# Value weights, late modulation rows and the first low parts: three edits in the front of an eight-core layer kernel

**Trace summary.** How to read it: one execution, slowest core, us unless ns; L and a number is a source line. 1 busy time by engine, 2 the same in 40 slices (tenths; PEclk the granted TensorE clock), 3 DMA queues, 4 the chain that set the end, 5 groups by cost and what they waited for, 6 DMA issues and landing times. The chain is left out here.

```text
span 927.4 us, 16830 instructions; the slowest of 8 cores (915.9 to 927.4 us)
## 1 busy us (share of the span) xinstructions
PE 672.3 (72%) x6718; PEld 403.5 (44%) x6718; DVE 507.6 (55%) x1063; ACT 259.5 (28%) x599; POOL 356.3 (38%) x366
## 2 busy tenths in 40 slices
PE   2588997785999965888888888777740755756655
PEld 2356884462464423666676776543330211111111
DVE  1546879535823679566656565425359533344433
ACT  2633332112212676233333232322410210111101
POOL 1203655300110027555544443320006878777620
PEclk7789998887987987799988876858875899799988
DMA  7965655547011530400000000019609899999991
GB/s 227 314 209 173 208 174 183 166 129 244 6 58 48 187 110 10 173 2 3 1 2 2 2 1 2 2 56 334 224 14 292 262 328 325 329 330 324 340 326 55
DMA packets 38910, 143.07 MB, mean 154 GB/s; under 512 B 6520, under 2 KB 8056, under 8 KB 35904
## 3 DMA queue, kind: packets, MB, share of 16 engines
q1 hardware_dynamic: 20416, 75.11, 25.2%
q0 software_dynamic: 18432, 67.12, 22.1%
HBM read 141.95 MB, written 0.26 MB: 153 GB/s over the span
## 5 line engine op out<-in xcount | busy, mean ns | idle before, releaser
L2760 PE MATMUL ps_y<-v_rows,weighted_token_of 128*64 128x512 f32 x256 | 129.2, 638 | 102.7 <-DMA v_rows<-in_v,slot_expert 58.2
L2715 DVE SCALAR_TENSOR_TENSOR u_rows<-u_rows,h_rows 128x1024 f32<-128x1024 f32 x64 | 77.7, 1224 | 105.3 <-DMA u_rows<-in_u,slot_expert 89.2
L2760 PEld LDWEIGHTS ps_y<-v_rows,weighted_token_of 128*64 128x64 f32 x256 | 32.5, 143 | 198.9 <-issue 156.2
L1154 POOL TENSOR_TENSOR lm<-lt,rwkv_masks 128x256 f32<-128x256 f32 x85 | 61.6, 731 | 116.2 <-PE ps_rs L1245 63.2
L2706 POOL DMA_INDIRECT u_rows<-in_u,slot_expert x64 | 63.8, 996 | 93.8 <-DVE slot_expert L2648 68.8
L2706 POOL DMA_INDIRECT v_rows<-in_v,slot_expert x64 | 81.5, 1274 | 34.5 <-PE ps_y L2760 22.1
L1201 ACT ACTIVATE xd<-ps_rs 128x256 f32<-128x256 f32 x85 | 32.6, 383 | 101.3 <-PE ps_rs L1245 84.8
L302 POOL TENSOR_TENSOR win_lo<-win_ring,win_hi 128x1024 fp32r<-128x1024 f32 x9 | 21.4, 2379 | 93.9 <-ACT win_hi L345 93.9
L1245 PE MATMUL ps_rs<-xd,td 64*64 64x64 f32 x1088 | 50.6, 239 | 8.7 <-DVE td L1492 3.4
L1245 PE MATMUL ps_rs<-ti,lm 64*64 64x64 f32 x1088 | 50.0, 242 | 8.2 <-DVEq L1491 3.4
L1487 DVE TENSOR_TENSOR ti<-ti,ps_rs 128x256 f32<-128x256 f32 x68 | 27.7, 407 | 45.1 <-PE ps_rs L1245 44.3
(11 more groups left out here) (474 smaller groups left out, 1459.5 us busy)
## 6 DMA issues: line engine op xcount, KB each, us to landing
wide<-in_w_wide SPq DMA_DIRECT2D x8, 2048.0 KB, 14.5
vM<-in_ada_rows SPq DMA_DIRECT2D x22, 512.0 KB, 4.1
gate_w<-in_w_wide SPq DMA_DIRECT2D x10, 1024.0 KB, 5.9
win_ring<-in_w_rw SPq DMA_DIRECT2D x14, 512.0 KB, 6.3
late_row<-in_ada_rows SPq DMA_DIRECT2D x10, 512.0 KB, 5.3
fX<-in_ada_w SPq DMA_DIRECT2D x2, 2048.0 KB
h_f<-in_ada_w SPq DMA_DIRECT2D x2, 2048.0 KB
x_slots<-in_x_slots SPq DMA_DIRECT2D x1, 2048.0 KB, 11.3
```

The source lines that it names most:

```text
L1154: off = g_.tensor_tensor(lm[g][:], lt[g][:], mask(1 - lanes[g][i].z, M_OFF + n, [P, PAIRS, C]), ALU.mult)
L2715: v.scalar_tensor_tensor(out=u[:, s % RU], in0=u[:, s % RU], scalar=1.0, in1=b.h2_rows[:], op0=ALU.mult, op1=ALU.mult, accum_out=dots[:, s ...
L2760: mm = pe.matmul(ps_y[k][0:TO, :], lhs[:, s // GROUP % 2, s % GROUP], vv[:, s % RV, k * (D // 2):(k + 1) * (D // 2)], start=(s == 0), stop ...
```

**Old kernel.**

| | before |
|---|---|
| median of three runs (lowest to highest) | 928.36 us (927.15 to 931.19) |
| the profiled execution | 929.17 us, of which 927.4 us is the span of core 4 |
| spans of the eight cores | 915.9 to 927.4 us |
| busy share of the span: TensorE, VectorE, ScalarE, GpSimd | 72%, 55%, 28%, 38% |
| mean granted TensorE clock, core 4 | 0.857 |

**Reference program.**

```
sh1, sc1, gt1, sh2, sc2, gt2 = split(silu(c) @ ada_w + ada_b)   # context: silu(c_ctx)
h  = rmsnorm(x, norm1_g) * (1 + sc1) + sh1                      # latent and context
P  = h @ w_in      # -> rw (RWKV columns), qk, mv (value columns), i, f, o, gates
rw = conv3(rw);  qk = conv3(qk);  mv goes to the mLSTM as it is
```

**Patch.** Four edits. `LATE_EACH` becomes a list: 3 rows on tiles 0 to 4, 1 on tiles 5 to 8, 6 on tile 9 (mk0), 7 on tile 10 (mk1); the sum stays 32. All late rows of a tile now stand behind its scaling. The load of `win_v` moves from the start of `phase_values` into the front's list on SyncE, behind the load of raw slot 3 (t = 12) and a wait for the products of all split tiles; it goes to the same address as before (the new allocation lies ahead of `h_hi` in the same place), and the wait for the last taps moves to TensorE, ahead of the value products. The low parts of tiles 0 and 1 are made in four instructions of 128x256 each, with the one signal on the last.

```diff
-LATE_EACH = 3
+LATE_EACH = (3, 3, 3, 3, 3, 1, 1, 1, 1, 6, 7)
...
-        rows_of = [range(t * LATE_EACH, min((t + 1) * LATE_EACH, LATE)) for t in range(n_tiles)]
+        rows_of = [range(sum(LATE_EACH[:t]), sum(LATE_EACH[:t + 1])) for t in range(n_tiles)]
+        b.value_in = sem("fr_value_in")
...
                     sp.dma_start(raw_slot(n), a["w_rw"][t]).then_inc(raw_in[n % 4], 16)
+                    if n == 3:
+                        for k in range(2):
+                            sp.wait_ge(mm_done[k], len(range(k, SPLIT_TILES, 2)))
+                        sp.dma_start(b.win_v[:], a["w_mv"]).then_inc(b.value_in, 16)
...
-                g.tensor_tensor(wl[:, k], ring[:, k], wh[:, k], ALU.subtract).then_inc(w_lo[k], 1)
+                parts = KT // 2 if t < 2 else 1
+                for m in range(parts):
+                    js = slice(m * KT // parts, (m + 1) * KT // parts)
+                    low = g.tensor_tensor(wl[:, k, js], ring[:, k, js], wh[:, k, js], ALU.subtract)
+                low.then_inc(w_lo[k], 1)
...
-                late_rows(t, slice(0, 2))
                 if t >= 5:
                     v.wait_ge(root2_done, 3)
...
-                late_rows(t, slice(2, None))
+                late_rows(t)
...
-            sp.dma_start(wv[:], a["w_mv"]).then_inc(v_in, 16)
...
             pe.wait_ge(v_in, 16)
+            for k in range(2):
+                pe.wait_ge(b.front_taps[k], tiles[k])
...
+                with ExitStack() as ahead:
+                    early = alloc(nc, ahead)
+                    early("select_room", [GROWS, UNITS, P])
+                    early("m_mask_room", [P, 2, QC])
+                    early("mlstm_g_room", [P, MH])
+                    b.win_v = early("win_v", [P, KT, MH * DV])
```

More of the change, by code:

```diff
@@ L1584, in phase_values @@
         ps_c = ctx.enter_context(nc.psum_tensor("ps_gc", [P, 512], F32))
-        v_in, small_in, next_in = sem("val_in"), sem("mlg_in"), sem("mls_in")
+        v_in, small_in, next_in = b.value_in, sem("mlg_in"), sem("mls_in")
         v_mm, v_out, g_mm = sem("val_mm"), sem("val_out"), sem("val_g_mm")
@@ L2840, in build_program @@
                 b.mlstm_g = later("mlstm_g", [P, MH])
-                b.win_v = later("win_v", [P, KT, MH * DV])
+                later("win_v_room", [P, KT, MH * DV])
                 b.gate_w = later("gate_w", [P, GATE_RING, GATE_KS, HALF])
```

**Effect.** Change in run time: -1.0%.

The changed kernel takes 920.99 us in the median (916.08 to 922.58), beside 929.0 us (927.15 to 931.19) for the kernel before: a ratio of 0.9897, with a 95% interval of 0.9861 to 0.9934. The profiled execution took 920.6 us; 918.8 us of it are the span of core 7, now the slowest. The spans of the eight cores run from 909.4 to 918.8 us.

What follows compares the result with a forecast made beforehand. The prediction saw one chain of waits: ScalarE for the scaling (31.4 us), TensorE for value weights (9.6), VectorE's gate chain for a small load (7.5). Sum: 929.17 - 8.0 + 0 = 921.2 us, range 915.5 to 927.

Steps and rivals of the forecast that it cites:

- Late rows behind the scaling: Tiles 5 to 8: last shift at 158.2 instead of 170.15, 12 us earlier; mk0 ends at 164.8.
- 10.49 MB in one queue that hardly empties: Loads from 158.5 to raw slot 7: at 266 GB/s mq0's weights land at 200.0, losing 1.9 us.
- gain eaten: Rival at mq0's weights: queue at 233 GB/s, 7.5 us later, 2.4 us of gain remain, 926.8; chance 0.21.
- slower: Rival at mq0's weights: slot 7 lands after 208.0, under 221 GB/s, so the kernel loses; chance 0.08.
- clear queue: Rival at mq0's weights: 298 GB/s gives 917.0, with pieces yielding 912.4; chance 0.09, including pieces that help.
- Value weights early: Values stage: `win_v` lands near 172, values start behind the gate rows at 211.9, not 219.56, and end at 242.1.
- Rows: Late rows moved to tiles 9 and 10: the 12 us won at mk0 are gone by mq0, 1.9 lost.
- Pieces: Low parts of tiles 0 and 1: turns the same in sum, taken as 0, bounds -4.6 to +1.2 us.
- The barrier and all that follows move by the same: Barrier and later stages: they move by the same 8.0 us as the end of the last turns.

Runs made afterwards that it cites:

- values last: The changed kernel with the load of `win_v` moved behind raw slot 8: 921.13 us, ratio 0.9901 to the kernel before.
- rows only: The kernel before with only the `LATE_EACH` list and the late rows behind the scaling: 928.6 us, ratio 0.9989.
- second execution: The changed kernel run and profiled once more, unaltered, against the kernel before: 922.94 us, quotient 0.9896.
- The filler: The changed kernel with three repeated, unused value products ahead of TensorE's wait for the gate chain: 920.41 us in one run.
- nine buffers: The changed kernel with six more row buffers, another load order and `win_v` loaded last: 913.24 us, ratio 0.9779 to the kernel before.

**Why the prediction came out as it did.**

The time and its direction were right; one step behind them was wrong, some terms were mis-sized, and part of the agreement is luck.

**Late rows behind the scaling: right.** Last shift 157.76 (158.2 predicted), mk0's end 163.86 (164.8).

**"10.49 MB in one queue that hardly empties": wrong as the cause.** This is the step that failed, although mq0 started at 200.20, where it said 200.0. The queue was as busy as taken, 259 GB/s from 168 to 196 beside the 266 of the sum, but the 2.1 MB of `win_v`, 7.9 us of that sum, delay nothing: without them the queue falls to 5 GB/s for 6 us and mq0 comes no earlier (values last, rows only). What holds the own weights is a chain of dependences: mk0's taps, then row 19 on VectorE, done at 168.3, then row 22 in the ring of three, then one row behind the other, with the raw slots behind them in SyncE's order. The sum left out the wait for row 19 and counted `win_v` instead, which landed at 172.2, and so came out nearly the same: that is luck. So is the core: mq0 starts between 195.8 and 200.6 on the eight cores, 198.3 in the mean. A changed order brings it forward by 6.2 us, a changed order with more buffers by 11.4. I had named the ring and the order, and then priced the stretch by bytes. I had put TensorE's wait at mq0's own slot, too; it ends at raw slot 5, at 196.34, and two own tiles of 1.9 us lead from there to mq0. The rivals built on the rate of the queue (gain eaten, slower, clear queue) counted these bytes as a delay as well. Behind 168 the ring and the rate are not separated: the queue is busy there, and with nine buffers it moved 313 GB/s from 164 to 170, which shows only that it can go faster.

**Value weights early: right, and most of the gain.** `win_v` landed at 172.2 (172.4), and the values start behind the gate rows. Alone it brings 0.8% of the 1.03%. Mis-sized: mq0 took 3.62 us where I had let it take 5.49; TensorE came to it running, at a granted clock of 0.79 (200.2 to 203.9) where it had been 0.50 before (198.1 to 203.7). So the values started at 209.69 and not at 211.9. They took 27.63 us, not 30.25, at a granted clock of 0.98 (210 to 244), where it had been 0.63 at their start. And the gate chain waited 1.31 us for ident, which I had said it would not; on four of the eight cores it did not. On the path to the barrier these errors nearly cancel, which is luck again: q and k were finished 2.0 us earlier than forecast (213.71, not 215.7), ident took 1.31 of that back, and the shorter values won nothing, since TensorE then waited 3.64 us for the gate chain, which took the forecast 26.74 (26.75).

**Rows: nothing that can be measured by themselves**, 0.9989. I had given them a loss of 1.9 us; the means of mq0 are 0.8 us (rows only), 2.1 and 0.3 us (the changed kernel, twice) earlier than before, about what repeats.

**Pieces: near 0, as taken.** The last low part of the first half came 0.5 us earlier, inside the bounds and near the value taken; the time of the run with the pieces alone, 0.8% to 0.0% below the kernel before, does not exclude more. VectorE's instructions were longer as long as the pieces ran, as taking turns would have it. The Trainium skill (SBUF — State Buffer, "Who interferes with whom") says that a VectorE instruction with two inputs in SBUF, the on-chip memory, and a GpSimd instruction that reads SBUF block each other for the whole instruction. The longer scalings (1.10 and 0.94 us beside pieces, 0.74 and 0.47 behind them) agree. By the 115 ns that the same page of the Trainium skill names in its section on the bandwidth pool, there for the time behind VectorE's end for which a DMA whose descriptors GpSimd writes stays blocked, this end would come 0.7 us later if six more turns each cost that, an estimate; it came earlier.

**"The barrier and all that follows move by the same": right in the mean, not on a core.** In the mean the barrier moved by 9.9 us and the end by 9.4 (8.1 and 10.2 in the second execution); from the slowest core before to the slowest after the barrier came at 243.6 instead of 252.3, and the span fell by 8.6. But core 4's span fell from 927.4 to 911.2, while core 7, whose barrier came 8 us earlier as well, went from 918.7 to 918.8. The end of the slowest of eight cores is thus as much a matter of the later stages as of the front. Part of it is seen: on all eight cores of this execution TensorE waits 2.3 to 3.7 us for the gate chain, and the next product group is 1.0 to 2.6 us longer than the 7.03 that seven cores had before; in the second execution six cores wait, up to 2.6 us, and six have the longer group. The filler took that away on seven cores without a gain at the end, and with nine buffers the 3.8 us that earlier rows won at the barrier were lost again behind it. What in the later stages takes these few microseconds stays open.

**What to carry to other kernels.**

A large load that is needed only much later is best issued in a stretch where the issuing engine itself is stuck and its queue is empty; look for the stretch in the DMA rate, and for the stuck wait in the issue order. Before pricing a late transfer by bytes and bandwidth, look whether its queue is busy at all: with a small ring of buffers and one engine that issues in order, a load is held by the release of a buffer several places ahead, and then buffers or order help, not fewer bytes ahead of that release. A hole closed at one engine shows up at the next: after the values no longer waited, the gate chain was late, and TensorE waited up to 3.7 us for it.

**What the runs showed of the hardware that was not expected.**

The first group of 16 products behind the barrier took 7.03 to 9.6 us on cores of the same kernel, and its length goes with the granted clock inside it. Where that was 1.00, the higher of the two levels, throughout, the group took 7.03 (cores 0 and 1, second execution). On core 7 of the first it was 0.50, the lower level, for the first 5 us, and the group took 9.57. On core 2 of the second it was 0.52 and then 0.79 over 2.5 us each, and the group took 8.73. Core 2 had not waited for the gate chain, and core 5 beside it took 9.59 behind a wait of 1.48 us, so the length of that wait does not explain it alone.

Raw slot 5 took the same 7.0 us from its issue to the own tile that waits for it with `win_v` long landed (189.34 to 196.34, after) and with `win_v` queued right behind it (188.01 to 195.01, values last).
